# A spare buffer split earlier at three seams of a two-block transformer, and one GpSimd subtraction moved behind the rotary embedding

### Which function is being tuned?

```python
# first block: mixer 0, gated feed-forward 0, attention 1, gated feed-forward 1 (all f32)
x = x + gate * rms_norm(mixer0(h) @ ab_w_out);   h = modulate(rms_norm(x))
x = x + gate * rms_norm((silu(h @ w_gate) * (h @ w_val)) @ w_down)
q, k, v = split(h @ att_w_in);  q, k = rotary(rms_norm(q)), rotary(rms_norm(k))
x = x + gate * rms_norm(softmax(q k^T) v @ att_w_out);   h = modulate(rms_norm(x))
...
# second block
x = x + _mamba2_mixer(_rms_norm(x, a_norm[i]), ssm_w_in[i], ...)
x = x + _conv_ffn(_rms_norm(x, ffn_norm[layer]), ffn_w_up[layer], ffn_conv_w[layer], ffn_w_down[layer])
```

### What was edited?

`third` moves from offset 56 K to 132 K of the arena, out of the region that holds the inputs of the product before the seam. At the three seams GpSimd now splits chunk 2 first, then 0, 1 and 3, and waits for two chunks of the preceding product fewer before it does so. SyncE (which loads chunks) and TensorE count the splits in the new order. At the attention of the first block, the subtraction for chunk 1 of the output projection waits for `rp.done`, the end of the rotary embedding.

```diff
-        third = (arena("third_hi", [P, 8, P], 56 * K, f32r), arena("third_lo", [P, 8, P], 60 * K, f32r))
+        third = (arena("third_hi", [P, 8, P], 132 * K, f32r), arena("third_lo", [P, 8, P], 136 * K, f32r))
...
-                        sp.wait_ge(split_done, self.chunk0 + RAW * i + j + 1)
+                        late = self.third is not None and isinstance(i, int) and i == 1 and j < SPL
+                        sp.wait_ge(split_done, self.chunk0 + RAW * i + j + (2 if late else 1))
...
-                self.loops(sp, turn)
+                self.loops(sp, turn, (1, 2) if self.third and not self.peel else None)
...
-                    for j in range(RAW):
+                    ahead = self.third is not None and isinstance(i, int) and i == 0
+                    for at_, j in enumerate((SPL, *range(SPL), *range(SPL + 1, RAW)) if ahead else range(RAW)):
...
-                        own = self.third is not None and isinstance(i, int) and n == SPL
+                        own = ahead and n == SPL
                         hi, lo = self.third if own else (s_hi[s][:, 0:self.kt], s_lo[s][:, 0:self.kt])
                         if own:
-                            pool.wait_ge(chunk_done, self.chunk0 + SPL)
+                            pool.wait_ge(chunk_done, self.chunk0)
...
-                        pool.wait_ge(hi_done, self.chunk0 + n + 1)
+                        pool.wait_ge(hi_done, self.chunk0 + RAW * i + at_ + 1)
...
-                    pe.wait_ge(split_done, RAW + self.chunk0 + SPL)
+                    pe.wait_ge(split_done, RAW + self.chunk0 + SPL + (1 if self.third else 0))
...
-        gm = OutGemm(w_att_out, 1, 8, lambda k: (o1_hi[k][:], o1_lo[k][:]), r, k_gate=lambda k: upto(at1.lo, k + 1))
+        gm = OutGemm(w_att_out, 1, 8, lambda k: (o1_hi[k][:], o1_lo[k][:]), r, k_gate=lambda k: upto(at1.lo, k + 1), after={1: rp.done})
```

### What does the profiler show before the change?

One profiled execution on the slowest core, in us unless ns is written; L12 is line 12 of the kernel. 1 busy time (PEld: TensorE's weight loads), 2 busy tenths in 40 slices (PEclk: granted clock), 3 DMA queues, 4 the chain that ended last, 5 costly groups with the idle time before them and its releaser, 6 DMA issues.

```text
span 3308.8 us, 41527 instructions
## 1 busy us (share of the span) xinstructions
PE 3192.6 (96%) x15832; PEld 2608.0 (79%) x15832; DVE 1578.6 (48%) x2380; ACT 914.2 (28%) x1662; POOL 1665.5 (50%) x880
## 2 busy tenths in 40 slices
PE   7999989999999899999989999999999998999998
PEld 3889868888999756788867877788888787888886
DVE  5887658722332863211037666525531365645521
ACT  3122331111353353111023245422211313722210
POOL 1540036665887404566645633366666563066664
PEclk9999999999999999999999999999999999999999
DMA  5540026632454101233312311133332222023332
GB/s 214 191 143 14 7 77 225 237 121 92 147 180 152 58 1 58 71 95 104 103 62 77 95 46 45 51 96 95 95 110 89 90 89 72 1 91 98 96 103 70
DMA packets 84552, 319.30 MB, mean 96 GB/s; under 512 B 9200, under 2 KB 10864, under 8 KB 83376
## 3 DMA queue, kind: packets, MB, share of 16 engines
q1 hardware_dynamic: 84400, 317.20, 29.2%
HBM read 315.06 MB, written 2.10 MB: 96 GB/s over the span
## 4 chain that ended last, share of the span: by engine, by line
PE 85%; DVE 8%; ACT 2%; issue 2%; POOL 2%; DMA 1%; SPq 0%; DVEq 0%; POOLq 0%; ACTq 0%
PE two L334 15%; PE two L336 15%; PE two L335 15%; PE two L469 7%; PE two L471 7%; PE two L470 7%; PE two L2125 1%; PE two L2105 1%; PE two L2701 1%; PE two L1513 1%; PE two L2703 1%; PE two L2702 1%; PE two L2687 1%; PE two L1516 1%; PE two L2248 1%
## 5 line engine op out<-in xcount | busy, mean ns | idle before, releaser
L334 PE MATMUL two<-h_hi,w_hi 128*128 128x512 f32 x2152 | 853.9, 397 | 12.1 <-DVE c_acc L2421 6.5
L336 PE MATMUL two<-h_hi,w_lo 128*128 128x512 f32 x2152 | 846.2, 393 | 0.0
L335 PE MATMUL two<-h_lo,w_hi 128*128 128x512 f32 x2056 | 805.6, 392 | 0.0
L283 POOL TENSOR_TENSOR w_lo<-w_raw,w_hi 128x1024 fp32r<-128x1024 f32 x299 | 736.1, 2463 | 33.4 <-ACT w_hi L358 10.2
L281 POOL TENSOR_SCALAR w_hi<-w_raw 128x1024 fp32r<-128x1024 f32 x279 | 295.9, 1060 | 777.0 <-issue 402.5
L334 PEld LDWEIGHTS two<-h_hi,w_hi 128*128 128x128 f32 x2152 | 405.9, 189 | 105.2 <-DVE c_acc L2421 7.7
L336 PEld LDWEIGHTS two<-h_hi,w_lo 128*128 128x128 f32 x2152 | 405.6, 188 | 89.8
L443 POOL TENSOR_SCALAR w_hi<-w_raw 128x1408 fp32r<-128x1408 f32 (+1 forms) x106 | 135.3, 1277 | 653.0 <-PE two L471 439.1
L335 PEld LDWEIGHTS two<-h_lo,w_hi 128*128 128x128 f32 x2056 | 387.6, 189 | 86.1 <-issue 1.4
L447 POOL TENSOR_TENSOR w_lo<-w_raw,w_hi 128x1408 fp32r<-128x1408 f32 (+1 forms) x112 | 337.6, 3015 | 24.4 <-DVE zx L2956 9.2
L469 PE MATMUL two<-hid_hi,w_hi 128*128 128x512 f32 x704 | 276.2, 392 | 0.0
(11 more groups left out here) (519 smaller groups left out, 5553.9 us busy)
## 6 DMA issues: line engine op xcount, KB each, us to landing
w_raw<-w_f0u SPq DMA_DIRECT2D x88, 512.0 KB, 3.6
row_raw<-ada SPq DMA_DIRECT2D x48, 512.0 KB, 5.3
w_raw<-w_ssm SPq DMA_DIRECT2D x48, 512.0 KB, 3.5
w_raw<-w_f0d SPq DMA_DIRECT2D x32, 704.0 KB, 4.0
w_raw<-w_f1u SPq DMA_DIRECT2D x44, 512.0 KB, 3.5
w_raw<-w_f2u SPq DMA_DIRECT2D x44, 512.0 KB, 3.5
w_raw<-w_f3u SPq DMA_DIRECT2D x44, 512.0 KB, 3.5
ada_raw<-ada SPq DMA_DIRECT2D x32, 512.0 KB, 3.7
```

The source lines that it names most:

```text
L283: nc.gpsimd.tensor_tensor(lo[:, 0:self.kt], w_raw[j][:, 0:self.kt], hi[:, 0:self.kt].bitcast(f32), ALU.subtract).then_inc(split_done, 1)
L334: nc.tensor.matmul(dst, w_h[:, k], hi, start=kk == 0, stop=False)
L335: nc.tensor.matmul(dst, w_h[:, k], lo, start=False, stop=False)
L336: last = nc.tensor.matmul(dst, w_l[:, k], hi, start=False, stop=kk == self.parts * self.kt - 1)
```

### How long did it take before?

| | value |
|---|---|
| time, median of 3 runs | 3312.74 us (3312.64 to 3313.58) |
| profiled execution, its own time | 3310.67 us |
| span of the profiled execution | 3308.8 us |
| granted TensorE clock, mean | 0.988 |
| PE busy | 3192.6 us (96%) |
| DVE busy | 1578.6 us (48%) |
| POOL busy | 1665.5 us (50%) |
| chain that ended last, by engine | PE 85%, DVE 8%, ACT 2%, issue 2%, POOL 2%, DMA 1% |

### What happened to the run time?

Run time stayed within half a per cent, down by 0.33%.

The kernel after the change takes 3300.7 us (3299.01 to 3303.13); before it was 3312.74 us. The ratio is 0.9967 with a 95% interval of 0.9955 to 0.9978: between 7.3 and 14.9 us came back. The profiled executions have spans of 3308.8 and 3298.8 us, 10.0 us apart.

What follows compares the result with a forecast made beforehand. In the seams the chain of waits was taken to run through VectorE, held up by GpSimd's split. 2.8 + 1.5 + 2.6 + 2.0 = 8.9 us, from 3312.7 to 3303.8; predicted 3304 us, 8 in 10 between 3301.5 and 3308.

Steps and rivals of the forecast that it cites:

- First seam: Two VectorE scalings beside GpSimd's third-chunk split, 4.32 us, would take about 1.5 us: 2.8 us back.
- Third seam: One VectorE addition takes 2.82 instead of 0.68 us and scalings lose some more: about 2.6 us back.
- First attention: A product with the cosines takes 2.71 instead of 0.69 us beside GpSimd's subtraction; holding that back gives 2.0 us.
- Second seam: GpSimd idles only 1.67 us, chunks 0 and 1 come about one microsecond later: 1.5 of 2.9 us lost gained.
- The strongest way to the other side: Earlier split holds up VectorE's sums of squares, delaying the norm's root by the scalings' gain: 3313 us or little more.

### Why was the prediction right in its direction and cause, and low by about a microsecond in one seam?

The cause of the outcome: GpSimd's split of a weight chunk, above all its subtraction (about 2.4 us alone), and an operation of VectorE that reads two tensors from SBUF, the on-chip memory that both engines read, hold each other up. Where they met, a scaling, an addition or a cosine product of 0.7 us took 2.7 to 2.8 us. Three such meetings in the seams, the stretches between two products where norm and scaling run (2.9 us each), and one in the rotary embedding (2.0 us) stood on the chain, and the change took them apart, the one in the second seam but for 0.25 us. With the split of chunk 2 moved to a later time instead of an earlier one the kernel took 3303.24 us (0.9973), so it is the overlap that costs and not when chunk 2 is ready; with the subtraction done twice in each seam it took 3318.24 us (1.0018), one more long operation of VectorE and 2.0 to 2.15 us more in each; with only the buffer moved it took 3312.13 us (1.000).

That VectorE has to read two tensors from SBUF for this shows in the trace of the kernel after. In the feed-forwards of the second block VectorE works on `two`, which lies in PSUM (the memory that TensorE writes to), and one tensor from SBUF. There the 176 scaled additions took 0.75 us each (0.747 to 0.752), these two in the middle of a subtraction:

```profile
2941.33 2.41 POOL L285 TENSOR_TENSOR w_lo<-w_raw,w_hi 128x1024 fp32r<-128x1024 f32 x1
2941.79 1.64 DVE L3006 SCALAR_TENSOR_TENSOR wk<-two,vec,wk 128x511 f32<-128x511 f32 x2 [0.97 <-ACT wk L2984]
```

- *First seam, 2.8 us forecast.* It was 2.91 us: two scalings went from 4.32 to 1.41 us. The whole split (447.11 to 450.81 us) fitted into GpSimd's idle time of 4.4 us ahead of chunk 0.
- *Third seam, 2.6 us forecast.* It was 2.93 us: an addition went from 2.82 to 0.68 us and the two scalings ahead of it from 2.34 to 1.57 us.
- *First attention, 2.0 us forecast.* The cosine product went from 2.71 to 0.69 us as forecast. In the kernel after, the 2.02 us reached the start of ScalarE's copies of the values (7.84 us behind the first key head's scaling instead of 9.86), and 1.74 us the softmax behind them, as the copies waited 0.35 us for TensorE in between. With this part of the change alone 2.45 us were there at the attention's end; why it is more than the 2.02 us is open. The held subtraction ran beside the maxima of the first softmax, which kept their 0.96 us.
- *Second seam, 1.5 us forecast.* This is the term that was mis-sized: it was 2.66 us. The prediction put chunks 0 and 1 about 1 us later each, because it set the added split against one idle stretch of GpSimd, the 1.67 us ahead of chunk 0. There was a second one ahead of chunk 1, in the trace of the kernel before:

```profile
1304.52 1.04 POOL L281 TENSOR_SCALAR w_hi<-w_raw 128x1024 fp32r<-128x1024 f32 x1 [1.65 <-issue]
```

The split of chunk 2 took 3.5 us, the two stretches give 3.3. Back to back (1291.38, 1294.89, 1298.82 us) chunk 0 came 1.8 us late, but chunk 1 began at 1298.82 us where the kernel before, moved by the 5.96 us that the kernel after was ahead by then, would have begun at 1298.56: 0.26 us late, not 1. VectorE was held up for 0.25 us (1.82 us for two scalings, against 1.57 in the same seam with the split moved behind the additions).

- *The strongest way to the other side*, that the early split would slow the sums of squares and so the root, did not happen. The last sum in the second seam did take 1.85 us instead of 1.04, but it had time: VectorE then waited 6.21 us for the root instead of 7.03, and the first scaling started 8.05 us behind that sum's start as against 8.07 before.
- *The sum.* 8.9 us were forecast; the four places give 2.91 + 2.66 + 2.93 + 1.74 = 10.2 us. The measured median, 3300.7 us, is 12.0 us below before and just under the low end of the range, 3301.5; the ratio 0.9967 stands for 10.9 us, and its interval (7.3 to 14.9 us) holds both sums. That the median lies up to 1.8 us beyond the four places is within this scatter, and nothing in the traces explains it.

The Trainium skill, page "SBUF — State Buffer", section "Who interferes with whom", says that a VectorE instruction with two inputs in SBUF contends with a GpSimd instruction that reads SBUF, because its second input comes through a shared read interface, and that issue order decides which of the two blocks. The traces agree: in the second seam of the kernel before the subtraction ran from 1309.52 to 1312.17 us, and the addition issued behind it, at 1309.89, ended at 1312.71 us, 2.82 us long instead of 0.68. The same section says that VectorE's tensor_reduce on this chip never contends. The reduction at the first softmax took its 0.96 us beside a subtraction, but it reads PSUM here, so it doesn't test this.

### What carries over to other kernels?

When VectorE is on the chain (norms, scalings, rotary embeddings between two products), look in the timeline for operations with the same shape and different durations: the long ones show where GpSimd holds it up, and what each costs is its duration less the clean one. Work of GpSimd that nobody waits for yet can go to either side of such a stretch; a wait for VectorE's last addition gave 8.6 us in the three seams here, without moving a buffer or an order. To fit work in ahead, set its clean duration against all of GpSimd's idle stretches up to the point where VectorE starts, not only the first: 3.5 us went into 1.67 and 1.65 us, and the 0.26 us left over cost 0.25 us where the whole meeting had cost 2.91.

Two more meetings of the same kind are left in the rotary embedding of the kernel after: two cosine products take 2.79 and 2.78 us (at 1118.72 and 1128.40 us) beside the subtractions of other chunks. What taking them apart would give, no run here shows.

### What did the runs show of the hardware that was not expected?

- The rounding (tensor_scalar, one input) also meets VectorE: in the kernels before and after it takes 1.49 us instead of 1.04 where it starts beside a two-input operation of VectorE, and with the split moved behind the additions an `h_lo` beside it took 1.19 us instead of 0.75. So the hold-up goes both ways, for a shorter time when VectorE's operation is the first.
- Executions of one and the same kernel lay up to 8 us apart (3308.82 to 3316.93 us over 31 runs of the kernel before). A single change of 2 us, as the hold at the attention (0.9991, interval 0.9982 to 1.0000), is seen clearly only in the trace.
